# Five of GpSimd's waits are taken out around the loop over further expert blocks

**Profiler page.** One profiled execution on the slowest core, in us unless ns is written; L12 is line 12 of the kernel. 1 busy time (PEld: TensorE's weight loads), 2 busy tenths in 40 slices (PEclk: granted clock), 3 DMA queues, 4 the chain that ended last, 5 costly groups with the idle time before them and its releaser, 6 DMA issues. The chain is left out here.

```text
span 2902.7 us, 31350 instructions
## 1 busy us (share of the span) xinstructions
PE 2664.5 (92%) x11888; PEld 2071.4 (71%) x11890; DVE 1873.7 (65%) x2504; ACT 1538.9 (53%) x1705; POOL 182.3 (6%) x160
## 2 busy tenths in 40 slices
PE   6999989994999999988979998598968999999998
PEld 5888868883888888866845443354856888888877
DVE  4112243536888988866443888764447989888964
ACT  4122120223787888766233555454317888788764
POOL 0000000001111111100000000100001111111100
PEclk8999989996999999998999999799978999999999
DMA  3223253216999999975011000000238999999851
GB/s 143 105 77 109 77 200 107 87 59 247 362 383 384 383 384 380 376 297 218 15 42 58 1 29 1 10 1 25 73 135 307 382 379 381 386 387 389 331 217 51
DMA packets 129828, 578.86 MB, mean 199 GB/s; under 512 B 29072, under 2 KB 33296, under 8 KB 75024
## 3 DMA queue, kind: packets, MB, share of 16 engines
q1 hardware_dynamic: 108080, 534.88, 48.4%
q0 software_dynamic: 19296, 33.60, 3.1%
q10 hardware_dynamic: 2304, 8.39, 0.7%
HBM read 549.52 MB, written 63.96 MB: 211 GB/s over the span
## 5 line engine op out<-in xcount | busy, mean ns | idle before, releaser
L1423 DVE TENSOR_TENSOR exp_w_lo<-experts_raw,exp_w_hi 128x2048 fp32r<-128x2048 f32 x400 | 909.4, 2289 | 145.3 <-ACT exp_w_hi L1420 136.8
L1420 ACT CAST exp_w_hi<-experts_raw 128x2048 fp32r<-128x2048 f32 x400 | 763.5, 1913 | 178.6 <-PE exp_ph L355 94.3
L353 PE MATMUL exp_ph<-exp_w_hi,exp_xT_hi 128*128 128x512 f32 x1200 | 477.5, 398 | 10.9 <-DVE exp_xT_lo L1411 10.6
L355 PE MATMUL exp_ph<-exp_w_hi,exp_xT_lo 128*128 128x512 f32 x1200 | 471.0, 393 | 0.0
L354 PE MATMUL exp_ph<-exp_w_lo,exp_xT_hi 128*128 128x512 f32 x1200 | 469.8, 392 | 0.0
L353 PE MATMUL exp_py<-exp_w_hi,exp_small 128*128 128x512 f32 x672 | 271.9, 405 | 16.1 <-DVE exp_small L1417 8.2
L353 PEld LDWEIGHTS exp_ph<-exp_w_hi,exp_xT_hi 128*128 128x128 f32 x1200 | 227.7, 190 | 57.8 <-DVE exp_xT_lo L1411 11.8
L355 PE MATMUL exp_py<-exp_w_hi,exp_small 128*128 128x512 f32 x672 | 264.9, 394 | 0.0
L354 PE MATMUL exp_py<-exp_w_lo,exp_small 128*128 128x512 f32 x672 | 264.2, 393 | 0.0
L355 PEld LDWEIGHTS exp_ph<-exp_w_hi,exp_xT_lo 128*128 128x128 f32 x1200 | 226.8, 189 | 48.9
L354 PEld LDWEIGHTS exp_ph<-exp_w_lo,exp_xT_hi 128*128 128x128 f32 x1200 | 227.3, 189 | 45.7
(11 more groups left out here) (334 smaller groups left out, 3909.7 us busy)
## 6 DMA issues: line engine op xcount, KB each, us to landing
experts_raw<-in_moe_w SPq DMA_DIRECT2D x400, 1024.0 KB, 7.9
gm_in_chunks<-in_a_w_in SPq DMA_DIRECT2D x8, 2048.0 KB, 8.6
gmlp_rows<-gin_act_out SPq DMA_DIRECT2D x64, 256.0 KB, 2.0
gout_v<-gmlp_rows SPq DMA_DIRECT2D x16, 512.0 KB, 5.0
gout_u<-gmlp_rows SPq DMA_DIRECT2D x16, 512.0 KB, 3.9
gout_raw<-in_a_w_out SPq DMA_DIRECT2D x16, 512.0 KB, 8.1
experts_raw<-in_ple_w_gate SPq DMA_DIRECT2D x8, 1024.0 KB, 6.6
at_in_chunks<-in_b_w_in SPq DMA_DIRECT2D x4, 2048.0 KB, 9.5
```

The costliest lines, as they stand in the source:

```text
L353: nc.tensor.matmul(out, x[0], w[0], start=first, stop=False)
L355: return nc.tensor.matmul(out, x[1], w[0], start=False, stop=last)
L1420: return nc.scalar.copy(w_hi[:, slot], raw[:, source])
L1423: return nc.vector.tensor_tensor(w_lo[:, slot], raw[:, source], w_hi[:, slot].bitcast(F32), ALU.subtract)
```

**Timings so far.**

- median of three runs: 2902.28 us (2900.92 to 2907.21)
- profiled execution: 2904.49 us, span 2902.7 us
- TensorE matmul busy: 2664.5 us (92%)
- VectorE busy: 1873.7 us (65%)
- ScalarE busy: 1538.9 us (53%)
- GpSimd busy: 182.3 us (6%), 160 instructions
- granted TensorE clock, mean: 0.956

**Reference program.**

```python
def hier_moe(h, w_group, b_group, w_expert, b_expert, w1, w3, w2):
    ...
    padded = (counts + MOE_BLOCK - 1) // MOE_BLOCK * MOE_BLOCK      # MOE_BLOCK = 128
    ...
    def expert_block(args):
        xb, e = args
        return (jax.nn.silu(xb @ w1[e]) * (xb @ w3[e])) @ w2[e]

    buf_y = lax.map(expert_block, (buf_x, block_expert)).reshape(R, D)
    y = buf_y[dest] * g_sorted[:, None].astype(buf_y.dtype)
    return jax.ops.segment_sum(y, tok_sorted, num_segments=T).reshape(B, S, D)
```

**Patch.** Ahead of the loop GpSimd no longer waits for the scatters of the 32 fixed blocks (two semaphores) and for the last gather of the fixed part. At the end of each pass it no longer waits for its own scatter and its own gather. Waits at the head of a pass (for the transposes and the gather before), and before the scatter's offsets are overwritten, stay as they were.

```diff
                     pool.indirect_dma_start(y_d, bass.IndirectOffsetOnAxis(ap=y_at[:], axis=0), yo[:, 0], None,
                                             bounds_check=bound["y"], oob_is_err=False).then_inc(y_out[0], 16)
-                    pool.wait_ge(y_out[0], j * 16 + 16 * (NE // 2 + 1))
-                    pool.wait_ge(x_in[0], j * 16 + (16 * (NE // 2 + 2)))
-
-                for done in y_out:
-                    pool.wait_ge(done, 16 * NE // 2)
-                pool.wait_ge(x_in[0], 16 * (NE // 2 + 1))
+
                 for_further(pool, more_step)
```

**Estimate beforehand.** It took TensorE, in two first-layer passes, to be bound by gathers GpSimd starts late: 2 us from the first, about 2 from the second, 1 from slowed matmuls, together 5 us, giving 2897.5 us, between 2891 and 2901.

**Outcome.** Run time stayed within half a per cent, down by 0.38%.

The changed kernel takes 2892.59 us (median of six runs, 2889.6 to 2894.92) against 2902.95 us for the kernel before in the same comparison: 10.4 us less between the medians. The ratio is 0.9962 with a 95% interval of 0.9952 to 0.9972, which is 8.1 to 13.9 us. The profiled execution took 2889.6 us with a span of 2887.5 us; it is the fastest of the six, where that of the kernel before was a little slower than its median, so the two traces differ by more than the medians do.

The account below looks back on a forecast made before the run.

Parts of the forecast that it names:

- the sum: Whole kernel: both passes' gains and faster matmuls, together 5 us, giving 2897.5 us.
- The first pass: First pass over further blocks, first layer: gather lands near 1300 instead of 1301.9 us, 2 us gained.
- 1.5 us of loading the count and of branches: GpSimd ahead of the first pass: this work stays, so the offsets copy could begin near 1286.8 us, 7.5 us earlier.
- VectorE's subtractions: First pass: three from 1286.27 us for 6.87 us, putting the first gather's issue near 1290.
- the median of 10.1 us used in the forecast: First pass: median landing where the earlier gather shares the DMA engines with weight loads; it lands near 1300.
- The second pass: Second pass over further blocks: less landing wait and less blocked issue gain about 2 us.
- The slowed matmuls: TensorE after each idle stretch: matmuls slowed to 0.63 us may give back another 1 us.
- The tail's own wait: End of the last pass: its wait ends nothing, since the tail waits for the same scatters itself.
- the far side: Earlier gathers could hold up weight pieces by more than TensorE gains, 3 us a pass: 2908.5 us; slower 0.04.

**Why the prediction was right on the cause and too small on the gain.**

**The main cause.** GpSimd's waits for the landing of its scatters delayed the next block's gather, and TensorE stood idle for that gather. Taking the waits out brought TensorE's idle time ahead of the transposes from 7.52 and 5.74 us to 2.09 us and none, 11.2 us in all, and the kernel from 2902.95 to 2892.59 us. With TensorE made independent of the gather, a kernel with GpSimd's waits and one without those ahead of the loop and for the pass's own scatter took the same time (2881.43 and 2882.68 us), so no other path worth 8 to 10 us is behind the gain. Of the five waits two can't have mattered: those for a gather stand once more, with the same count, at the head of the pass that follows.

**The size.** The forecast was 5 us less, 2897.5 us (2902.28 less 5 is 2897.3, a rounding), and gave a chance of 0.56 to a change within 0.2% and 0.40 to a larger gain. The gain was 10.4 us, 0.36%, twice as much, and the time stands 1.6 us above the lower end of the range of 2891 to 2901 us. Both passes were mis-sized the same way, so the range held by its width and not by the sum.

**Where the change acts: right.** The forecast placed it in two passes of the first layer, with TensorE waiting for the landing in both. With the three waits ahead of the loop taken out alone (2894.73 us against 2900.54) the idle time was 1.67 and 5.60 us, with the two at the end of a pass taken out alone (2891.67 us) 6.41 us and none: each group delayed one gather, the first pass's and the second's.

**The first pass: too small, 2 us forecast, 5.4 measured.** The forecast left 1.5 us of loading the count and of branches between the scatter and the copy of the offsets; 0.36 us was measured. That work no longer stood behind the scatter; when it ran instead, the trace does not show. The forecast also let VectorE's subtractions hold the gather's issue back to about 1290 us. The copy came in 0.7 us ahead of the first subtraction, and the gather's issue, which GpSimd began 0.33 us into it, ended 0.94 us behind that one and not behind all three. It began 2.34 us after the scatter's start, which is 1286.6 us on the clock of the kernel before, 8.7 us earlier than there. Of these 3.3 us were lost again: transposes began 9.84 us after the issue's start (1295.58 - 1285.74), close to the median of 10.1 us used in the forecast, where the later gather of the kernel before had taken 6.55 us (1301.88 - 1295.33). Split at the issue's end, 1.8 of the 3.3 us is the longer issue itself (2.90 us beside VectorE's subtraction instead of 1.07), and 1.5 came behind its end (6.94 us instead of 5.48). There the last scatter was still in flight (it landed 8.7 us after its issue, about 1292.1 us) and the DMA engines were 0.99 busy from 1285.7 to 1295.6 us, against 0.60 from 1295.3 to 1301.9 us in the kernel before; the runs don't separate the two. So 8.7 us of earlier issue, less 3.3, gave 5.4 us.

**The second pass: too small, about 2 us forecast, all 5.74 us of idle time gone.** The forecast counted part of the 2.95 us of landing wait and a shorter issue. In fact the copy began as the scatter's issue ended and 0.04 us ahead of VectorE's next subtraction, and took 0.19 us instead of 1.62. So the gather's issue came 4.4 us earlier behind the scatter, and it landed 6.7 us after its start instead of 8.4, about 0.3 us before TensorE began the transposes. That the idle time went to nothing, and not to a fraction of a microsecond, is by that margin. What this gather carries also matters: two passes run, and the second gathers for a block that does not follow. In the kernel before its queue moved 144 packets and 0.00 MB from 1322.4 to 1331 us, where the first pass's gather moved as many packets and 0.04 MB. TensorE waited 5.74 us for rows that nothing uses.

**The slowed matmuls: present as forecast, but not the 1 us.** The forecast let fewer matmuls at 0.63 us give back 1 us. In the kernel before 5 of them follow the first pass's idle time and 7 the second's, 0.43 us from start to start instead of 0.23, with a granted clock of 0.50, the lower of its two levels, from 1302 to 1307 us and a mean of 0.76 from 1336 to 1343. After the change 11 follow the first pass's transposes and none the second's, with a granted clock of 0.50 from 1300 to 1306 us and of 1.00 from 1306 to 1330. The first pass so lost 1.2 us where the second gained 1.4, 0.2 us net. The transposes of the second pass gave more: from their start to that of the next ones 1.77 us passed in the kernel before, at the low clock, and 1.01 after. From the second transposes to the tail's first copy 2.54 us were won (15.11 to 12.57), though no idle time for a gather lies there.

**The tail's own wait and the far side: as forecast, as far as the traces show.** The forecast gave nothing to the wait at the end of the last pass, since the tail waits for the same scatters itself. No run took that wait out alone; the tail's first load of scattered rows starts 2.57 us after the last scatter's issue in the kernel before (1347.84 - 1345.27) and 2.58 us after the change (1334.25 - 1331.67). That the earlier gathers hold up the weight loads, to which the forecast gave 0.04, did not come true: in the loop no engine waited for the load of a weight piece, before or after.

**What to carry to other kernels.**

A wait for the landing of a transfer on an engine that also issues the next transfer can be paid at the consumer of the next one: look for the idle time there, count the issue's delay from the event that really frees the buffer, and take out what other waits already cover. To tell whether such waits matter at all, free the consumer in an experiment: if the time is then the same with and without them, they lie on no other path that the noise lets one see. An earlier issue can buy less than it moves, here 5.4 of 8.7 us: in its new place the issue met VectorE's subtraction, which cost 1.8 us, and the transfer met busier DMA engines and a scatter in flight, behind which it took 1.5 us more. And look at what the last pass of a loop that works ahead asks for: here it waited for a block that did not exist.

**What the runs showed of the hardware.**

Beside a VectorE subtraction GpSimd's small operations took longer, and their ends followed its end. The gather's issue took 1.07 us in the kernel before, when VectorE was idle, and 2.90 us after, beginning 0.33 us into a VectorE subtraction and ending 0.94 us after the 2.29 us of that one; the copy of 128 offsets took 0.18 us free and 2.02 us in the kernel with the waits kept and TensorE made independent of the gather, from 1311.34 to 1313.36, when this subtraction ended at 1313.32 (timeline of VectorE of that kernel):

```profile
1311.03 2.29 DVE L1423 TENSOR_TENSOR exp_w_lo<-experts_raw,exp_w_hi 128x2048 fp32r<-128x2048 f32 x1 [0.44 <-ACT exp_w_hi L1420]
```

The Trainium skill, GPSIMD Engine Reference, section "Key points", says that GpSimd shares its SBUF interfaces with VectorE and contends with VectorE instructions that have two SBUF inputs. The trace agrees as far as it goes: these subtractions read two SBUF tiles, and the copy beside one took 2.02 us instead of 0.18. Where VectorE ran three subtractions back to back, in the changed kernel's first pass, the issue ended 0.94 us after the first and was not held for all 6.86 us.

The matmuls slowed to 0.63 us weren't expected to move from one pass to the other. With the three waits ahead of the loop out alone, 1.67 us of idle time left the products behind the first pass's transposes at full speed, and after the whole change 2.09 us did not; with TensorE independent of the gather and the waits out, both passes had slowed matmuls without any wait for a gather, and with the waits in, neither pass had any. What decides that, these runs don't show; it makes up to 2.6 us of difference in a pass between profiles of like kernels (13 matmuls at 0.20 us each).
